# Four inverse levels with one product and a turned mirror, in a mixer stage put in another order

**Trace summary.** How to read it: one execution, slowest core, us unless ns; L and a number is a source line. 1 busy time by engine, 2 the same in 40 slices (tenths; PEclk the granted TensorE clock), 3 DMA queues, 4 the chain that set the end, 5 groups by cost and what they waited for, 6 DMA issues and landing times.

```text
span 1695.0 us, 22406 instructions
## 1 busy us (share of the span) xinstructions
PE 1537.0 (91%) x8143; PEld 1320.1 (78%) x8143; DVE 1190.2 (70%) x1216; ACT 965.2 (57%) x842; POOL 38.6 (2%) x57
## 2 busy tenths in 40 slices
PE   4998999989998999998769899998999989999985
PEld 3977888888878787787569688897988787777764
DVE  4658766465657888888656677656555588898985
ACT  2664444535533877877536735445435357878873
POOL 3000000000000000000010000000000000000000
PEclk9999999999998999999979999999999989999998
DMA  7544344444425899999465343444444368999991
GB/s 230 161 138 153 116 135 135 145 134 144 143 99 212 311 349 344 349 347 358 164 193 157 122 156 112 137 141 147 131 140 146 124 234 331 350 338 354 351 353 68
DMA packets 101661, 349.71 MB, mean 206 GB/s; under 512 B 7736, under 2 KB 8416, under 8 KB 76960
## 3 DMA queue, kind: packets, MB, share of 16 engines
q1 hardware_dynamic: 98560, 339.03, 57.3%
q0 software_dynamic: 2976, 9.07, 1.9%
HBM read 347.03 MB, written 1.05 MB: 205 GB/s over the span
## 4 chain that ended last, share of the span: by engine, by line
PE 65%; DVE 16%; issue 9%; ACT 8%; SPq 0%; DMA 0%; PEldq 0%; PEld 0%; DVEq 0%; POOL 0%; ACTq 0%
PE pb L515 9%; PE pb L517 9%; PE pb L516 9%; DVE wlo L1811 7%; ACT whi L1221 3%; PE pc L805 3%; PE pb L828 3%; PE pb L524 3%; PE pb L526 3%; PE pb L527 3%; PE pc L885 2%; PE pc L817 2%; PE pc L887 2%; ACT whi_m L983 2%; PE pc L818 2%
## 5 line engine op out<-in xcount | busy, mean ns | idle before, releaser
L1400 DVE TENSOR_TENSOR wlo_m<-raw,whi_m 128x2048 fp32r<-128x2048 f32 x128 | 295.1, 2306 | 329.2 <-ACT whi_m L983 324.6
L983 ACT ACTIVATE whi_m<-raw 128x2048 fp32r<-128x2048 f32 x128 | 244.1, 1910 | 450.0 <-PE pb L517 344.0
L1811 DVE TENSOR_TENSOR wlo<-raw,whi 128x2048 fp32r<-128x2048 f32 x128 | 292.8, 2289 | 60.4 <-ACT whi L1221 60.4
L1221 ACT ACTIVATE whi<-raw 128x2048 fp32r<-128x2048 f32 x128 | 244.2, 1909 | 48.5 <-PE pc L887 30.1
L515 PE MATMUL pb<-whi_m,xth 128*128 128x512 f32 x576 | 233.2, 405 | 9.5 <-DVE wlo_m L1400 9.5
L516 PE MATMUL pb<-wlo_m,xth 128*128 128x512 f32 x576 | 226.5, 393 | 0.0
L517 PE MATMUL pb<-whi_m,xtl 128*128 128x512 f32 x576 | 226.3, 393 | 0.0
L817 PE MATMUL pc<-whi,xg 128*128 128x512 f32 x512 | 202.9, 396 | 20.8 <-DVE wlo L1811 20.8
L818 PE MATMUL pc<-wlo,xg 128*128 128x512 f32 x512 | 199.7, 390 | 0.0
L1811 DVE TENSOR_TENSOR wlo<-more,whi 128x2048 fp32r<-128x2048 f32 x64 | 143.8, 2286 | 5.9 <-ACT whi L1221 5.8
L817 PEld LDWEIGHTS pc<-whi,xg 128*128 128x128 f32 x512 | 96.1, 188 | 52.7 <-DVE wlo L1811 33.5
(11 more groups left out here) (363 smaller groups left out, 2609.8 us busy)
## 6 DMA issues: line engine op xcount, KB each, us to landing
raw<-in_w_in SPq DMA_DIRECT2D x96, 1024.0 KB, 5.7
raw<-in_moe_w_gate SPq DMA_DIRECT2D x64, 1024.0 KB, 6.7
raw<-in_moe_w_up SPq DMA_DIRECT2D x64, 1024.0 KB, 5.4
more<-in_moe_w_down SPq DMA_DIRECT2D x64, 1024.0 KB, 6.8
raw<-in_w_branch SPq DMA_DIRECT2D x24, 1024.0 KB, 5.1
raw<-in_w_out SPq DMA_DIRECT2D x8, 1024.0 KB, 5.0
mbias<-in_merge_b POOLq DMA_DIRECT2D x12, 256.0 KB, 4.0
x<-in_x SPq DMA_DIRECT2D x1, 1024.0 KB, 5.8
```

The lines of the kernel that those rows point to most:

```text
L983: A.do(fn(whi_m[:, u % 2], raw[:, u % RAW], ACT.Copy), mix_hi, lay * MIX_UNITS + u + 1)
L1221: A.do(fn(whi[:, c % SPLIT], ring(c), ACT.Copy), split_hi, base + c + 1)
L1400: V.do(tt(wlo_m[:, u % 2], raw[:, u % RAW], whi_m[:, u % 2].bitcast(F32), ALU.subtract), mix_lo, lay * MIX_UNITS + u + 1)
L1811: V.do(tt(wlo[:, c % SPLIT], ring(c), whi[:, c % SPLIT].bitcast(F32), ALU.subtract), split_lo, base + c + 1 + RING)
```

**Starting point.**

| | us |
|---|---|
| median of 3 runs | 1697.78 (1696.69 to 1699.16) |
| profiled execution, its own time | 1696.74 |
| its span in the profile | 1695.0 |
| TensorE busy in the span | 1537.0 (91%) |
| VectorE busy | 1190.2 (70%) |
| ScalarE busy | 965.2 (57%) |
| GpSimd busy | 38.6 (2%) |

**Computes.**

```python
def _gated_delta(q, k, v, g, beta):              # per chunk of tokens and head
    ...
    a = jnp.where(strict, jnp.einsum('bhtk,bhsk->bhts', kb, kc) * decay, 0.0)
    sol = lax.linalg.triangular_solve(a, rhs, left_side=True, lower=True, unit_diagonal=True)
    ...

def _token_mixer(x, ...):
    proj = x @ w_in                              # 12,296 columns
    y_ret = jax.nn.silu(r_g) * _head_groupnorm(_retention(q, k, v))
    y_gdn = jax.nn.silu(g_z) * _head_rms(_gated_delta(q, k, v, g, beta), gdn_g)
    y_hg = jax.nn.sigmoid(h_g) * _head_rms(_hgrn2(q, k, v, log_f), hg_g)
    projected = jnp.einsum('bsnv,nvd->bsnd', branches, w_branch)
    merged = jnp.sum(jax.nn.sigmoid(m_g + merge_b) * projected, axis=2)
    return merged @ w_out

def reference(x, positions, ...):
    for l in range(2):
        x = _layer_norm(ALPHA * x + _token_mixer(x, ...), ln1_g[l], ln1_b[l])
        x = _layer_norm(ALPHA * x + _moe(x, ...), ln2_g[l], ln2_b[l])
    return x
```

**Change tried.** Level 0 of the inverse has no products any more: `at` is turned, and VectorE copies it and its turn under the masks. In levels 1 to 4 `yz` makes only the product for `ui`; `ui` is then turned on TensorE (`inverse_u`), and ScalarE copies the turn to `ti`. The order of the steps on all engines is changed, the roots of the branch norms are taken by GpSimd as a power, and the last four units of the mixer come in another order. Of the diff:

```diff
+TURNED = (1, 2, 3, 4)
+LAST_UNITS = [(NBLK - 2, 0), (NBLK - 1, 0), (NBLK - 2, 1), (NBLK - 1, 1)]
 # CORE
-         ("x0", "a", (0, 1)), ("h2", "v", (2, 3)), ("yz0", "v", ALL), ("ryt", "va", ALL), ("x1", "a", (0, 1)),
-         ("h3", "v", (2, 3)), ("yz1", "v", ALL), ("h4", "v", (2, 3)), ("x2", "a", (0, 1)), ("h5", "v", (2, 3)),
...
+         ("x0", "v", (0, 1)), ("h2", "v", (2, 3)), ("x1", "a", (0, 1)), ("ryt", "va", ALL), ("yz1", "v", (2, 3)),
+         ("h3", "v", (2, 3)), ("u1", "a", (0, 1)), ("x2", "a", (0, 1)), ("h4", "v", (2, 3)), ("yz2", "v", (2, 3)), ("h5", "v", (2, 3)), ("u2", "a", (0, 1)),
...
 # GpSimd
+                def root(src, i, signal):
+                    nc.gpsimd.tensor_tensor(rstd[:, :], src, rms_eps[:, :], ALU.add).then_inc(root_sum, 1)
+                    pool.wait_ge(root_sum, lay * 3 + i)
+                    nc.gpsimd.tensor_tensor(rstd[:, :], rstd[:, :], nhalf[:, :], ALU.pow).then_inc(signal, 1)
...
 # TensorE
                 def inverse_x(l):
                     core(f"x{l}")
                     if l == 0:
                         need("gkk_in")
-                    else:
-                        need("level_t", l, LEVELS)
+                        for i in range(8):
+                            last = turn(pc[:, i // 4, (i % 4) * P:(i % 4) * P + P], at[:, i, :])
+                        last.then_inc(core_done, 1)
+                        return
+                    need("level_t", l, LEVELS)
+                    if l - 1 in TURNED:
+                        pe.wait_ge(core_read["a"], lay * READS["a"] + READ_AT["a"][f"u{l - 1}"])
...
                 def inverse_yz(l):
                     core(f"yz{l}")
                     for i in range(8):
-                        if l < LEVELS - 1:
+                        if l < LEVELS - 1 and l not in TURNED:
                             mm(pc[:, i // 4, (i % 4) * P:(i % 4) * P + P], ui[:, i, :], xi[:, i, :], start=True, stop=True)
                         last = mm(pc[:, 2 + i // 4, (i % 4) * P:(i % 4) * P + P], xi[:, i, :], ui[:, i, :], start=True, stop=True)
...
+                def inverse_u(l):
+                    core(f"u{l}")
+                    need("level_t", l + 1, LEVELS)
+                    for i in range(8):
+                        last = turn(pc[:, i // 4, (i % 4) * P:(i % 4) * P + P], ui[:, i, :])
+                    last.then_inc(core_done, 1)
...
-                project(7, xt)
-                keys()
-                h_level(0)
+                project(7, xt)
+                project(8, xt, mid=keys_and_level)
...
                 inverse_x(0)
                 project(11, xt, mid=lambda: h_level(2))
-                inverse_yz(0)
+                inverse_x(1)
                 project(12, xt, mid=lambda: turned("ryt", y, "y_done", 1, 3))
-                inverse_x(1)
+                inverse_yz(1)
                 both_parts("ryt")
-                project(13, yt2, mid=lambda: h_level(3))
-                inverse_yz(1)
+                project(13, yt2, mid=lambda: level_and_turn(3, 1))
+                inverse_x(2)
...
-                project(17, xt, rows=False, mid=lambda: h_level(7))
-                inverse_yz(3)
+                project(17, xt, rows=False, mid=lambda: level_and_turn(7, 3))
+                inverse_x(4)
                 project(18, xt, mid=lambda: h_level(8))
                 attend("hout", ...)
                 project(19, xt)
-                inverse_x(4)
-                project(20, xt, rows=False, mid=lambda: inverse_yz(4))
+                inverse_yz(4)
+                project(20, xt, rows=False, mid=lambda: inverse_u(4))
                 inverse_x(5)
...
                 project(29, yt2, mid=lambda: merged_half(0))
+                project_out(0)
                 merged_half(1)
-                project(30, yt2, parts="mt")
-                project(31, yt2)
+                for i in range(1, 4):
+                    project_out(i)
...
-                keep_busy(pb[:, 0, :], 20)
+                keep_busy(pb[:, 0, :], 8)
...
 # ScalarE
+                def inverse_u(l):
+                    src = two(f"u{l}")
+                    read(fn(ti[:].rearrange("p i t -> p (i t)"), src, ACT.Copy), f"u{l}")
...
                 def rms(name):
...
-                    A.do(fn(ss[:, :], ss[:, :], ACT.Ln, scale=1.0 / HV, bias=eps[:, 0:1]))
-                    A.settle()
+                    A.tell(s["squares"])
...
-                around(5, mid=forget_exps)
+                core("gnorm")
+                read(fn(sq[:]..., pc[:]..., ACT.Ln, bias=eps[:, 0:1]), "gnorm")
+                A.settle()
+                A.do(fn(hg, hg, ACT.Exp, scale=-1.0))
+                give(fn(he, he, ACT.Exp, scale=-1.0), "hf_exp")
+                around(5)
...
                 rms("hout")
-                give(fn(rstd[:, :], ss[:, :], ACT.Exp, scale=-0.5), "rms_rstd", 1, 2)
                 activate(18, 0, ACT.Sigmoid)
+                pre(19)
                 conv_act(2)
-                around(19, lambda: activate(19, 1, ACT.Sigmoid))
-                inverse_x(4)
-                around(20, lambda: conv_copy(20))
+                post(19)
+                activate(19, 1, ACT.Sigmoid)
+                around(20, lambda: conv_copy(20), mid=lambda: inverse_u(4))
...
 # VectorE
                 def inverse_read(l):
-                    if l < LEVELS - 1:
+                    if l < LEVELS - 1 and l not in TURNED:
                         V.do(v.copy_predicated(ti[:], mcast(mask[:, l, :], 8), pc[:, 0:2, :]...))
...
+                core("x0")
+                V.hold()
+                V.do(v.copy_predicated(ui[:], mcast(maskt[:, 0, :], 8), at[:]))
+                read(v.copy_predicated(ti[:], mcast(mask[:, 0, :], 8), pc[:, 0:2, :]...), "x0")
+                V.settle()
+                V.tell(s["level_t"])
...
                 around(18, mid=last_scores)
-                around(19, mid=lambda: rms_scale("hout", 1))
+                rms_scale("hout", 1)
+                around(19)
+                inverse_read(4)
```

More of the change, by code:

```diff
@@ L139, in build_decoder @@
         lgk, lbk = lgkb[:, 0:KD], lgkb[:, KD:2 * KD]
-        nhalf = sb("nhalf", [P, 2])
-        room = sb("room", [P, 104])
+        nhalf, rms_eps = sb("nhalf", [P, 8]), sb("rms_eps", [P, 8])
+        room = sb("room", [P, 90])
         stats, mv = sb("stats", [P, 8, 12]), sb("mv", [P, 8, 2])
@@ L262, in build_decoder @@
         core_read = {"v": sem("core_read_v"), "a": sem("core_read_a")}
+        root_sum = sem("root_sum")
         setup_v, setup_a, setup_p = sem("setup_v"), sem("setup_a"), sem("setup_p")
@@ L268, in build_decoder @@
                  "xh_ready", "layer_open", "centered", "xl_ready", "chosen_ready", "moe_ready", "acc_done", "level_t",
-                 "ba_raw", "ba_exp", "wba_ready"]
+                 "ba_raw", "ba_exp", "wba_ready", "squares"]
         s = {name: sem(name) for name in names}
@@ L363, in _ @@
                     sp.sem_inc(held["sp"], 1)
-                    sp.dma_start(raw[:, u % RAW], unit_source(BLOCKS[u // 2], u % 2, lay)).then_inc(raw_in[u % RAW], 16)
+                    b, half = LAST_UNITS[u - MIX_UNITS + 4] if u >= MIX_UNITS - 4 else (u // 2, u % 2)
+                    sp.dma_start(raw[:, u % RAW], unit_source(BLOCKS[b], half, lay)).then_inc(raw_in[u % RAW], 16)
                 sp.wait_ge(mix_lo, lay * MIX_UNITS + MIX_UNITS)
@@ L423, in merge_bias @@
                     pool.dma_start(mbias[:, :], bcast(merge_b[lay, base:base + 512])).then_inc(mbias_in, 16)
+                def root(src, i, signal):
+                    nc.gpsimd.tensor_tensor(rstd[:, :], src, rms_eps[:, :], ALU.add).then_inc(root_sum, 1)
+                    pool.wait_ge(root_sum, lay * 3 + i)
+                    nc.gpsimd.tensor_tensor(rstd[:, :], rstd[:, :], nhalf[:, :], ALU.pow).then_inc(signal, 1)
                 pool.dma_start(gain[:], bcast(hgrn_g[lay])).then_inc(gain_in, 16)
-                for i in range(3):
+                for i in range(2):
                     merge_bias(i)
+                pool.wait_ge(s["rvar"], lay + 1)
+                root(rstd[:, :], 1, s["rrstd"])
+                merge_bias(2)
                 pool.wait_ge(core_done, lay * NCORE + CORE_AT["h8"])
@@ L432, in _ @@
                 pool.dma_start(lnb1, bcast(ln1_b[lay])).then_inc(ln_in, 16)
+                pool.wait_ge(s["squares"], lay * 2 + 1)
+                root(ss[:, :], 2, s["rms_rstd"])
                 pool.wait_ge(core_read["v"], lay * READS["v"] + READ_AT["v"]["hout"])
@@ L435, in _ @@
                 pool.dma_start(gain[:], bcast(gdn_g[lay])).then_inc(gain_in, 16)
-                for i in range(3, 6):
+                for i in range(3, 5):
                     merge_bias(i)
+                pool.wait_ge(s["squares"], lay * 2 + 2)
+                root(ss[:, :], 3, s["rms_rstd"])
+                merge_bias(5)
                 pool.wait_ge(s["ln_var"], lay * 2 + 1)
@@ L563, in inverse_yz, with level_and_turn @@
                     last.then_inc(core_done, 1)
```

(140 more changed lines are left out.)

11 lines of the change are left out of this document (4 added, 7 removed).

**Outcome.** Change in run time: -3.7%.

The changed kernel takes 1633.9 us (median of 4 runs, 1633.64 to 1637.17) against 1698.47 us for the kernel before; the ratio is 0.9625, with a 95% interval of 0.9608 to 0.9642. It is 64.6 us faster, where 38 us and a range of 18 to 54 us were forecast. The profiled execution has a span of 1632.1 us.

A forecast was written before the change was run, and what follows sets the result against it. TensorE was taken to bound the mixer stages. Cut products of 8.1 us and 11 of 15.4 us of waits made 19 us a layer, 38 us in two, so 1660 us, range 1644 to 1680.

The forecast's parts named there:

- In the mixer stages TensorE sets the pace.: Mixer stages: TensorE bounds the time, with projections following one another, small products in the gaps and few waits.
- The cut products: Inverse: products swapped for turns, 3.6 us in levels 1 to 4 and 4.5 us in level 0, 8.1 us a layer.
- The waits, 15.4 us a layer: Mixer: 7.5 us HGRN2 output read, 4.7 us splits, 3.2 us group norm read; 11 of 15.4 us counted as returned.
- The small waits and the tail: Smaller waits in the tail were left at zero gain.
- 4.7 us for splits, the longer of the two behind the same root of the delta rule.: Two split waits, 4.7 us a layer, aimed at by the reordering; the longer placed behind the delta rule's root.
- The reason given for the HGRN2 wait: HGRN2 output read, 7.5 us: root on GpSimd, scaling ahead of the next split, level 4's product begun earlier.
- The feared late splits: Reordered halves: splits fall behind, new turns wait; 25 to 30 us a layer lost, near 1708 us; chance of slower 0.04.
- VectorE loses five predicated: VectorE was to lose five predicated copies a layer, while ScalarE gets four copies.
- The 12 keep-busy products less: Fewer keep-busy products were left at zero gain.

**Why the prediction was wrong: the waits were booked too low.**

The direction was right; the size was not. The change brought 64.6 us (1698.47 to 1633.9), and 38 us with a range up to 54 were forecast. The main cause of the measured outcome is the new order of steps, which keeps TensorE from waiting: with the new order and all products of the old inverse, the kernel took 1639.5 us, 58.9 us less than before.

The prediction's steps:

- "In the mixer stages TensorE sets the pace." Right. Where waits went, the blocks behind them moved up; the two mixer stages are 30.9 and 31.5 us shorter, of 62.9 us of the span.
- The cut products, put at 8.1 us a layer. The durations were right (1.78 us a product, 0.87 us a set of turns, before and after). Not all of it arrived. In the new order they brought 5.6 us in two layers, since level 1's product now follows turns whose banks VectorE reads late (2.7 us of wait), and then runs at half rate (3.5 for 1.95 us). Made alone in the old order, with level 4 as before, the cut brought 4.5 of the 14.4 us computed for it, by the same mechanism at another place (3.75 us of wait, 16 turns in 3.67 for 1.91 us).
- The waits, 15.4 us a layer, of which 11 were counted as returned, since the squares and the scaling would remain. This is the step that failed. Nearly all of them went (0.6 us is left for splits). The wait for the HGRN2 output was 7.5 us long, and block 20 now follows block 19 9.4 us sooner; the remaining squares and scaling run behind block 19's products and cost nothing. The two longest waits of the front went with 4.6 us of half rate behind them: the new order of blocks 4 to 8 alone made the kernel 23.9 us faster, of which only 14.7 are the lengths of waits.
- What the sum had no term for: the half rate behind a wait, 6.3 us a layer (1.7 and 2.9 us at the front, 1.7 behind the HGRN2 output). TensorE ran 15 instructions in 3.56 us behind the wait of 7.5 us, at a mean granted clock of 0.64 over the next 5.2 us, that is partly at 1.2 and partly at 2.4 GHz. With idle products put into three of the waits, and the waits kept, the same 15 took 1.94 us at 1.00, and the kernel was 7.8 us faster. The Trainium skill (TensorE: Matmul & The Clock Gate, Terms) puts the penalty of a throttled time at that time times one less the granted ratio, so half of it. By that rule, an estimate, the 3.43 us in which the whole product ran at the lower level cost 1.7 us, and the trace agrees: at the full rate such a product takes 1.70 us.
- The small waits and the tail, left at zero. The order of the last four units gained 2.8 us a layer (a wait of 2.6 us ahead of the turns of `merged` is gone), the small decay chain and the split behind it 1.9, and the delta rule's output 1.1. Together these unpriced terms are some 11 us.
- For the second layer that makes 4.3 us of products, 15 of waits, 6.3 of half rate and 5.8 of unpriced terms, some 31 us as an estimate from the numbers above, where the trace has 31.5 us and the prediction's sum was 19.
- "4.7 us for splits, the longer of the two behind the same root of the delta rule." Wrong in place: the longer, 3.8 us, stood in block 7, where VectorE ran scans and differences ahead of a split whose high part had been there for 5 us. The one at the delta rule's output was 0.9 us.
- The reason given for the HGRN2 wait named three causes at once. VectorE's scaling ahead of its split, alone, brought 12.6 us of the 18.8 us that the two layers gain there. The GpSimd roots brought little: with both RMS roots back on ScalarE the kernel took 1633.55 us, as long as with them on GpSimd, though the second layer's mixer stage was 1.4 us longer, 0.3 of it at the HGRN2 output and the rest at a split at the delta rule's output. The earlier place of level 4's product did not matter, as the kernel with the old inverse in the new order has it in its old place and shows the same 9.4 us. What is left, some 6 us, goes with ScalarE's split ahead of its SiLU; with the scaling moved alone TensorE waited 2.4 us for just that split. That move was not tried by itself, so its share is argued and not shown.
- The feared late splits cost 0.6 us a layer. Where the small products went, the splits had ScalarE and VectorE nearly free: a split's two parts are 4.2 us in a half of 5.46 us. "VectorE loses five predicated" copies was four: level 0 still takes two, and the profile has 18 for the inverse in the two layers where it had 26.
- The 12 keep-busy products less, behind the router, whose results nobody reads. From the router's first product to the expert stage's first gather it is 13.9 us in both layers, where it was 15.7 in the first and 14.1 in the second; a wait of 3.3 and one of 2.5 us took their place. Nothing of it can be seen in the total: from the end of the first mixer stage to block 0 of the second layer it is 350.1 us, where it was 350.3. No run took them out alone.

Not settled is how the last 22 us of the order's 58.9 us divide. The front alone and the scaling alone bring 36.5 us; the rest is put down to the places above by the two traces laid side by side, and no run isolated the tail, the small decay chain or the delta rule's output.

**What to carry to other kernels.**

Price a wait of TensorE at its length and the slow products behind it, read from the durations of the instructions that follow it; here that made 7.5 us into 9.4. For each such wait look first at what the late engine did before: VectorE stood idle until 1177.2 us for a split, while the scaling, next but one in its order, had all its input from 1170.6 us on. Then the order of its instructions is wrong, not its speed, and two moved lines brought 12.6 us. A cut of TensorE's work pays only as far as the banks and operands of what moves up are ready; look up who reads them last before counting it.

**What the runs showed of the hardware.**

More work made the kernel faster. With 122 more products whose results nobody reads, and nothing taken out, it was 7.8 us faster than before, as TensorE's granted clock behind the longest of the waits was then 1.00 and not 0.64. The length of a wait does not tell by itself what follows. A wait of 2.7 us in the changed kernel, and one of 2.0 us in the kernel with the filled waits, were followed by work at half rate (3.48 us for 1.95, and 3.55 for 1.96), while one of 2.6 us in the kernel before was not (8 turns in 1.09 us, and 1.04 behind no wait), nor those of 0.85 and 0.9 us.

With the roots on ScalarE it went from Square to Ln to Exp with a load ahead of each, 1.28 us long, and the activation started 1.3 us after the load did. The Trainium skill (ScalarE: Activation LUTs, What ACT_TABLE_LOAD costs) gives 1.283 us for the load, and the traces agree with that; it adds 1.38 us of drain to each switch, and here no such gap shows on either side of the load, so a switch cost 1.3 us and the measurement decides.
